# Chunked attention with the values stationary: normalised probabilities are turned and streamed, and the output comes feature-major

### Which function is being tuned?

```python
def chunked_rel_attention(q, k, v, rel_bias):      # chunks of 64 queries, band of 576 keys
    ...
    scores = jnp.einsum("bcqhd,bckhd->bhcqk", qc, kb).astype(jnp.float32) * (dh ** -0.5)
    scores = scores + rel_bias_band(rel_bias).astype(jnp.float32)[None, :, None]
    ...
    probs = jax.nn.softmax(scores, axis=-1).astype(v.dtype)
    out = jnp.einsum("bhcqk,bckhd->bcqhd", probs, vb)
    return out.reshape(b, s, h * dh)

def hybrid_layer(...):
    ...
    oa = chunked_rel_attention(qa, ka, va, rel_bias)
    ob = stick_breaking_attention(qb, kb, vb)
    mixed = jnp.concatenate([rms_norm(oa) * g_a, rms_norm(ob) * g_b], axis=-1) @ w_out
    x = x + gate_mix[:, None, :] * mixed
```

### What does the change do?

The probabilities are multiplied by the reciprocal of their sum before they are turned (scale2, on VectorE), and the turning waits for this. In the values matmuls the operands change places: the values (128 keys x 64 features) are stationary, and the turned probabilities (128 keys x 128 queries) are streamed past them, three matmuls for each block of keys in place of two. The output is 64 features x 512 queries, and ScalarE copies it to SBUF (evac2), where it already stands in the layout that the projection wants. So head_out and the turning of the output at steps 74 to 77 go, and ScalarE and VectorE split the output from SBUF. The squares are made by GpSimd and summed over features by eight matmuls with a column of ones, early in the stick-breaking attention (at its turn NB + 1).

```diff
...
@@ -419,6 +420,10 @@
 
             pair, hh, qt = stick_step(z)[:3]
             return pair * 4 + qt // 4 * 2 + hh
+
+        def out_features(side, pair, half):
+
+            return rows2[:, 2 * pair + half, side * HB:(side + 1) * HB]
 
         def half2_ended(z):
 
@@ -667,7 +672,7 @@
             for c, (u, slot, _, _) in enumerate(SEG["out2"]["rows"]):
                 if c == 0:
                     sp.wait_ge(gate_out, 32)
-                    sp.wait_ge(oa_sq, 8)
+                    sp.wait_ge(oa_sums, 1)
                     sp.dma_start(mix_gate[:, :], bass.AP(gate_rows, 0, [[0, P], [1, D]])).then_inc(mix_gate_in, 16)
                 if c == 4:
                     sp.wait_ge(b_pv, 3 * NB)
@@ -802,11 +807,28 @@
             for c in range(2):
                 split("ffa", None, c)
             pool.wait_ge(w_ready, UN["in2a"] + 2)
+            def add_squares(side, totals, sem_, landed, pairs=range(4)):
+                for n in range(4 * pairs[0], 4 * pairs[-1] + 4):
+                    pair, half, part = n // 4, n % 4 // 2, n % 2
+                    f, total = out_features(side, pair, half)[:, part * 2 * P:(part + 1) * 2 * P], totals[n % 4]
+                    pool.wait_ge(landed, 4 * pair + 2 * half + 2)
+                    if n < 4:
+                        pool.tensor_tensor(total[:, :], f, f, ALU.mult).then_inc(sem_, 1)
+                    else:
+                        pool.wait_ge(sem_, max(2 * n - 4, 4))
+                        pool.tensor_tensor(sq_pair[:, :], f, f, ALU.mult).then_inc(sem_, 1)
+                        pool.wait_ge(sem_, 2 * n - 3)
+                        pool.tensor_tensor(total[:, :], total[:, :], sq_pair[:, :], ALU.add).then_inc(sem_, 1)
+
             for i in range(SEG["in2a"]["n"]):
                 for c in range(2 if i == 0 else 0, SEG["in2a"]["units"]):
                     split("in2a", i, c)
+                    if (i, c) in ((1, 2), (1, 5)):
+                        add_squares(0, sq_a, oa_sq, o_half, [c // 3])
             for c in range(5):
                 split("in2b", 0, c)
+                if c in (2, 4):
+                    add_squares(0, sq_a, oa_sq, o_half, [2 + c // 4])
 
 
         @block.tensor
...
@@ -1331,7 +1352,7 @@
                     term(1, 2, *b_small).then_inc(s_done, 1)
 
             def turn2(z):
-                pe.wait_ge(p_ready, N1 + z + 1)
+                pe.wait_ge(scaled, N1 + z + 1)
                 if z:
                     pe.wait_ge(pt_lo_s, N1 + z)
                 for j in range(step2(z)[3]):
@@ -1343,19 +1364,18 @@
                 v = att2[pair % 2]["v"]
                 if z % 16 == 0:
                     pe.wait_ge(jb_lo, 4 * NJ1 + NL2 * pair + 6)
-                    if pair == 0:
-                        pe.wait_ge(o_done, 4)
                 g = pair * 4 + qt // 4 * 2 + hh
                 if qt % 4 == 0 and g >= 2:
                     pe.wait_ge(o_half, g - 1)
                 pe.wait_ge(pt_lo_s, N1 + z + 1)
-                o = pt[:, hh, (qt % 4) * P:(qt % 4 + 1) * P]
+                o = pt[0:64, hh, (qt % 4) * P:(qt % 4 + 1) * P]
                 for j in range(n):
                     kt = qt - n + 1 + j
-                    pe.matmul(o.rearrange("p (a b) -> p a b", b=64), pT2_hi[:, z % 2, j * P:(j + 1) * P],
-                              v[:, kt, :, hh, :], start=j == 0, stop=False, skip_group_check=True)
-                    last = pe.matmul(o[:, 0:64], pT2_lo[:, z % 2, j * P:(j + 1) * P], v[:, kt, 0, hh, :],
-                                     start=False, stop=j == n - 1, skip_group_check=True)
+                    v_hi, v_lo = v[:, kt, 0, hh, :], v[:, kt, 1, hh, :]
+                    p_hi, p_lo = pT2_hi[:, z % 2, j * P:(j + 1) * P], pT2_lo[:, z % 2, j * P:(j + 1) * P]
+                    pe.matmul(o, v_hi, p_hi, start=j == 0, stop=False, skip_group_check=True)
+                    pe.matmul(o, v_hi, p_lo, start=False, stop=False, skip_group_check=True)
+                    last = pe.matmul(o, v_lo, p_hi, start=False, stop=j == n - 1, skip_group_check=True)
                 last.then_inc(pv_done, 1)
 
             scores2(0)
@@ -1368,6 +1388,14 @@
                     jobs2(0, 1 + z // 16, PLAN_A[1] if z == 0 else [] if z == 1 else PLAN_A[z % 16])
                 if z >= 2:
                     outputs2(z - 2)
+
+            def square_sums(totals, ready, out_ap, done):
+
+                pe.wait_ge(*ready)
+                for r in range(out_ap.shape[1]):
+                    last = pe.matmul(out_ap[:, r:r + 1], totals[r // 2][:, r % 2 * P:(r % 2 + 1) * P],
+                                     ones[:, 0:1], start=True, stop=True)
+                last.then_inc(done, 1)
 
             def scores3(z0):
 
@@ -1396,6 +1424,8 @@
                 pe.wait_ge(b_w, z + 1)
                 if z >= 2:
                     pe.wait_ge(b_ws, z - 1)
+                if z == NB + 1:
+                    square_sums(sq_a, (oa_sq, 28), pt[:, 3, HB - 8:HB], oa_sums)
                 for j in range(nt):
                     last = pe.transpose(pt[:, 2 + z % 2, j * P:(j + 1) * P], stick[:, z % 3, j * P:(j + 1) * P],
                                         ident[:, :])
@@ -1407,7 +1437,7 @@
                 if z % NB in (0, 8):
                     pe.wait_ge(jb_lo, 4 * NJ1 + NL2 * (4 + pair) + (5 if z % NB == 0 and pair else 6))
                     if z == 0:
-                        pe.wait_ge(o_done, 8)
+                        pe.wait_ge(o_half, 16)
                 if qt % 4 == c == 0 and half_of(z) >= 2:
                     pe.wait_ge(o_rows, half_of(z) - 1)
                 pe.wait_ge(b_ws, z + 1)
@@ -1421,10 +1451,7 @@
 
             def turn_mixed(b, bank):
 
-                if b < 8:
-                    half, src = b // 4, rows2[:, :, b % 4 * P:(b % 4 + 1) * P]
-                else:
-                    half, src = b // 4 - 2, rows2[:, :, HB + b % 4 * P:HB + (b % 4 + 1) * P]
+                half, src = b // 4 - 2, rows2[:, :, HB + b % 4 * P:HB + (b % 4 + 1) * P]
                 for r in range(4):
                     last = pe.transpose(bank[:, r * P:(r + 1) * P], src[:, 4 * half + r, :], ident[:, :])
                 last.then_inc(tp_done, 1)
@@ -1443,13 +1470,8 @@
                 last.then_inc(c0_done, 1)
 
             def beside3(s):
-                if 74 <= s < 78:
-                    for b in range(2 * (s - 74), 2 * (s - 73)):
-                        if b < 2:
-                            pe.wait_ge(jb_lo, 4 * NJ1 + NL2 * 8)
-                        else:
-                            pe.wait_ge(tp_lo, TPJ["o2"] + b - 1)
-                        turn_mixed(b, pd[:, 0, b % 2 * HB:(b % 2 + 1) * HB])
+                if s == 74:
+                    pe.sem_inc(tp_done, 8)
                 elif 78 <= s < 94:
                     first_half_row(s - 78)
                 elif 94 <= s < 98:
@@ -1854,7 +1876,16 @@
                     act.wait_ge(pv_done, N1 + z - 1)
                 act.activation(pT2_hi[:, z % 2, 0:n], ptT[:, 0:n], ACT.Copy).then_inc(pt_hi_s, 1)
 
-            for z in range(N2 + 2):
+            def evac2(g):
+                pair, half, hh = g // 4, g // 2 % 2, g % 2
+                act.wait_ge(pv_done, N1 + 16 * pair + 8 * half + 6 + hh + 1)
+                act.activation(out_features(0, pair, half)[64 * hh:64 * hh + 64, :], pt[0:64, hh, :], ACT.Copy)\
+                    .then_inc(o_half, 1)
+
+            for z in range(N2 + 3):
+                g = half2_ended(z - 3)
+                if g is not None:
+                    evac2(g)
                 if 2 <= z < N2 + 2:
                     parts2(z - 2)
                 if 1 <= z <= N2:
@@ -1888,9 +1919,15 @@
                 return (rows2[:, 4 * hf:4 * hf + 4, HB + 64 * head:HB + 64 * head + 64],
                         pt[:, g % 2, :].rearrange("p (r c) -> p r c", c=P))
 
-            def mixed_hi(b, bank):
+            def mixed_hi(b, bank=None):
                 job, half, kt = TPJ["o2"] + b, b // 4 % 2, b // 8 * 4 + b % 4
-                act.wait_ge(tp_done, job + 1)
+                if bank is None:
+                    bank = out_features(b // 8, b % 4, half)
+                    if b == 8:
+                        act.wait_ge(c0_done, 16)
+                    act.wait_ge(o_half, 4 * (b % 4) + 2 * half + 2)
+                else:
+                    act.wait_ge(tp_done, job + 1)
                 act.activation(actT_hi[:, kt, half * HB:(half + 1) * HB], bank, ACT.Copy).then_inc(tp_hi, 1)
 
             def mix_weight_hi(c):
@@ -1906,16 +1943,11 @@
                 act.activation(junk, rows2[:, r, HB:D], ACT.Square, accum_out=ssq[:, 8 + r:9 + r]).then_inc(ob_sq, 1)
 
             def beside3(s):
-                if 2 <= s < 10:
-                    if s > 2:
-                        act.wait_ge(oa_sq, s - 2)
-                    act.activation(oa_junk[:, :], rows2[:, s - 2, 0:HB], ACT.Square,
-                                   accum_out=ssq[:, s - 2:s - 1]).then_inc(oa_sq, 1)
                 if 72 <= s < 76:
```

(57 more changed lines are left out.)

### What did one profiled run look like?

The page is one execution under the profiler, slowest core; times in us unless marked ns, Lnnn a source line. Parts: engine busy times, 40 slices in busy tenths (PEclk is TensorE's granted clock), DMA queues, the critical chain, the costliest instruction groups (busy, mean ns, idle before and its releaser), DMA issues.

```text
span 2634.6 us, 32495 instructions
## 1 busy us (share of the span) xinstructions
PE 2556.0 (97%) x12496; PEld 2120.1 (80%) x12496; DVE 1533.7 (58%) x2345; ACT 793.5 (30%) x1353; POOL 189.3 (7%) x94
## 2 busy tenths in 40 slices
PE   8999999999999999998999999999999999999998
PEld 6777887888888888787888888887788888888886
DVE  6668365444444446656355588888566464646466
ACT  2245041110111011446334465554532121212122
POOL 6303400000000000000222200000000000000000
PEclk9986999999999999998999999998999999999999
DMA  4401603322332234013111001021012121212011
GB/s 123 36 9 64 94 28 96 94 84 80 96 94 83 74 98 127 17 54 111 33 35 35 27 23 33 17 97 41 17 56 65 32 64 32 64 32 66 29 56 72
DMA packets 201576, 157.05 MB, mean 60 GB/s; under 512 B 56184, under 2 KB 176512, under 8 KB 201472
## 3 DMA queue, kind: packets, MB, share of 16 engines
q1 hardware_dynamic: 183344, 124.94, 16.6%
q10 hardware_dynamic: 18128, 30.71, 4.4%
HBM read 147.23 MB, written 11.56 MB: 60 GB/s over the span
## 4 chain that ended last, share of the span: by engine, by line
PE 91%; DVE 5%; ACT 2%; issue 1%; DMA 1%; SPq 0%; ACTq 0%; DVEq 0%
PE pd L818 26%; PE pd L820 26%; PE pd L819 26%; PE pt L1338 1%; PE pd L1385 1%; PE pt L1416 1%; PE pd L1307 1%; PE pt L1400 1%; PE pt L818 1%; PE pt L1355 1%; PE pt L1418 1%; PE pt L838 1%; PE pt L820 1%; PE pt L819 1%; PE pt L1357 1%
## 5 line engine op out<-in xcount | busy, mean ns | idle before, releaser
L818 PE MATMUL pd<-actT_hi,st_hi 128*128 128x512 f32 x1872 | 749.9, 401 | 7.1 <-DVE st_lo L2233 3.7
L820 PE MATMUL pd<-actT_hi,st_lo 128*128 128x512 f32 x1872 | 734.2, 392 | 0.0
L819 PE MATMUL pd<-actT_lo,st_hi 128*128 128x512 f32 x1872 | 733.7, 392 | 0.0
L818 PEld LDWEIGHTS pd<-actT_hi,st_hi 128*128 128x128 f32 x1872 | 354.6, 189 | 78.1 <-ACT evac L1573 4.0
L820 PEld LDWEIGHTS pd<-actT_hi,st_lo 128*128 128x128 f32 x1872 | 354.1, 189 | 76.1
L819 PEld LDWEIGHTS pd<-actT_lo,st_hi 128*128 128x128 f32 x1872 | 354.7, 189 | 66.9
L818 PE MATMUL pd<-mv_hi,hid_hi 128*128 128x512 f32 x864 | 337.8, 391 | 3.5 <-DVE acc L2548 1.5
L819 PE MATMUL pd<-mv_lo,hid_hi 128*128 128x512 f32 x864 | 336.9, 390 | 0.0
L820 PE MATMUL pd<-mv_hi,hid_lo 128*128 128x512 f32 x864 | 336.7, 390 | 0.0
L1704 ACT ACTIVATE mv_hi<-raw 128x1024 fp32r<-128x1024 f32 x54 | 55.9, 1056 | 602.0 <-PE pd L820 478.1
L1573 ACT ACTIVATE evac<-pd 128x1024 f32<-128x1024 f32 x76 | 77.9, 1025 | 452.6 <-PE pd L820 452.6
(11 more groups left out here) (340 smaller groups left out, 3761.4 us busy)
## 6 DMA issues: line engine op xcount, KB each, us to landing
raw<-in_w_ff SPq DMA_DIRECT2D x64, 512.0 KB, 3.9
ada_raw<-in_w_ada ACTq DMA_DIRECT2D x64, 384.0 KB, 3.2
raw<-in_w_up SPq DMA_DIRECT2D x44, 512.0 KB, 3.8
raw<-in_w_in SPq DMA_DIRECT2D x30, 512.0 KB, 3.7
raw<-in_w_down SPq DMA_DIRECT2D x22, 512.0 KB, 3.3
acc<-in_x SPq DMA_DIRECT2D x16, 512.0 KB, 8.6
raw<-in_w_out SPq DMA_DIRECT2D x12, 512.0 KB, 3.4
raw<-in_w_ple_gate SPq DMA_DIRECT2D x8, 512.0 KB, 3.8
```

What stands on the lines that cost most here:

```text
L818: pe.matmul(out_ap, a_hi, b_hi, start=start, stop=False, skip_group_check=check)
L819: pe.matmul(out_ap, a_hi, b_lo, start=False, stop=False, skip_group_check=check)
L820: return pe.matmul(out_ap, a_lo, b_hi, start=False, stop=stop, skip_group_check=check)
```

### How long did it take before?

| What | us |
| --- | --- |
| Median of 3 executions (lowest, highest) | 2643.29 (2640.94, 2649.07) |
| Span of the profiled execution, first to last instruction (no other time of it is given) | 2634.6 |
| TensorE busy, whole span | 2556.0 (97%) |
| VectorE busy, whole span | 1533.7 (58%) |
| ScalarE busy, whole span | 793.5 (30%) |
| Chunked attention, first to last values matmul | 1272.4 to 1521.9 |
| One exponential, 128 x 640 (ScalarE) | 0.827 |
| One bias and maximum, 128 x 640 (VectorE) | 0.824 |
| One pass of head_out, 128 x 256 (VectorE; three for each of 16) | 0.42 |
| Squares of the chunked output, 128 x 512 (ScalarE; 8) | 0.64 |

### What was expected?

TensorE was taken to set the pace in the chunked attention, busy 242.60 of 250 us. The terms -10 - 3 - 3 + 6 summed to -10 us, giving 2633 us, range 2614 to 2656.

### What happened to the run time?

The kernel now needs 0.96% more time.

The changed kernel takes 2666.41 us (median of 4, 2659.97 to 2672.16), the kernel before 2642.11 us (median of 4, 2637.83 to 2649.07): the ratio is 1.0096, 95% interval 1.0071 to 1.0121. The change makes it slower by about 24 us. The profiled span grows by 23.6 us, from 2634.6 to 2658.2.

What follows compares the result with a forecast made beforehand.

Steps and rivals of the forecast that it cites:

- new waits on TensorE: Chunked attention: 64 normalisations on VectorE lengthen each step's chain, uncovered in steps without projection matmuls; 6 us lost.
- Values matmuls: Chunked attention: three matmuls with 64-column loads replace two; a key block falls from 0.22 to 0.18 us, saving about 10.
- The strongest way to be slower: Chunked attention: the 64-column load costs the full 0.104 us, +24 us, about 2657 us; slower by any way 0.19.
- 32 transposes of the output fewer: Later, at the output's turning: 32 transposes leave TensorE, at 0.104 us each, saving 3.3 us, summed as 3.
- 3 us more from the wait and the low clock there: Around the removed output transposes: TensorE waits less for VectorE and spends less time at the low clock, saving 3 us.

### Why was the prediction wrong?

It forecast 2633 us, faster by 10, and the kernel became slower by 24 (2666.41 for 2642.11, ratio 1.0096). The direction was wrong, and not for the reason that it named as the strongest one against it.

**The main cause, which it had no term for.** The step that failed is the new waits on TensorE: the forecast put them at 6 us, all from the normalisation, and put ScalarE's new copy at nothing. TensorE's idle time in the chunked attention rose by 24.4 us (9.6 to 34.0); with the copy moved to the end of ScalarE's step it was 11.9. The copy of the finished output from PSUM moved from VectorE to ScalarE, and the change put it first in ScalarE's step. There it waits for TensorE to end the values matmuls of that head. Behind it in the same queue stands the split of the turned probabilities of the next step, whose input had long been there, and TensorE's next turning needs that split. So at these places TensorE's turning waited through copy, split and low part, and TensorE, with only the next scores to do, stood idle for 0.75 to 2.36 us at a time. With the copy alone moved behind the exponential, the chunked attention fell from 282.0 to 255.0 us and the kernel to 0.9977 of the time before (0.9958 to 0.9997). With nothing but the wait put into the kernel before, that kernel took 1.0068 of its time (1.0042 to 1.0093). The prediction counted work by engine and asked whether an engine had room; ScalarE was busy 110 of 282 us. Room was not the question, but the place in the queue. The kernel's text told it: ScalarE's copy waits on values matmuls that TensorE issues last in its step, while the split behind it waits on a turning that TensorE issues first.

**Values matmuls: saves 10 us.** Right in direction, too large. A 64-column weight load was not in any row; the trace of the changed kernel has the matmuls 0.06 us apart, as estimated, and a block at 0.18 for 0.22. The Trainium skill (TensorE: Matmul & The Clock Gate, "LDWEIGHTS (loading the stationary operand)") lets the load go by columns; the rows agree, though no run separates the shorter load from the 128 streamed columns as what sets the 0.06. But the first block of a step is cheap in the old order too, 0.14 us in place of 0.22. Timeline of TensorE, a step of five blocks, from its first values matmul to the next scores, before:

```profile
1306.34 0.22 PE L1355 MATMUL pt<-v2a,pT_hi 128*128 128x128 f32 x1
1306.40 0.25 PE L1357 MATMUL pt<-v2a,pT_lo 128*128 128x64 f32 x1
1306.48 0.30 PE L1355 MATMUL pt<-v2a,pT_hi 128*128 128x128 f32 x1
...
1307.47 0.49 PE L1307 MATMUL pd<-k_hi2a,q_hi2a 64*128 64x128 f32 x2
```

and in the changed kernel:

```profile
1446.26 0.22 PE L1376 MATMUL pt<-pT_hi,v2a 128*64 128x128 f32 x1
...
1447.25 0.50 PE L1328 MATMUL pd<-k_hi2a,q_hi2a 64*128 64x128 f32 x2
```

That is 1.13 and 0.99 us, so 0.14 for five blocks, 0.028 a block and 6.7 us for 240, if shorter steps save in proportion (not measured). With the copy moved, TensorE's busy time in the chunked attention is 249.34 - 243.12 = 6.2 us below that of before.

**The strongest way to be slower: a full slot for the third matmul, +24 us.** It gave 2657 us, by a mechanism that did not happen: a matmul took 0.06 us and not 0.104. The number is also added up wrong. It put the 24 us on top of the forecast of 2633, which already has the 10 us saved that would then be missing; with its own terms, -3 - 3 + 6 + 24, it is 2667 us, within 1 us of what was measured. That is luck: a near number is no evidence for the story behind it.

**Normalising: 6 us of new waits on TensorE.** It costs nothing that the runs can show. Leaving out the passes changed the chunked attention from 282.0 to 281.9 us, and with the copy moved from 255.0 to 254.8, though it takes 50 us of work from VectorE (0.78 us for each of 64, where the forecast had 0.6). In the steps without projection matmuls TensorE's turnings already waited for the low part of the turned probabilities: 10 such waits of 6.7 us in all before, 16 of 10.1 us with the copy moved, 13 of 8.7 us with the passes left out as well.

**32 transposes of the output fewer, 3 us, and 3 us more from the wait and the low clock there.** The stretch around them went from 22.2 to 21.4 us. TensorE's busy time in it fell from 18.05 to 14.36 us, but VectorE's is 20.22 and 20.00: VectorE sets its end, with the split of the output weights and of the output, which the prediction itself noted would stay. TensorE only waited more, and its granted clock in the stretch was 0.63 in place of 0.77. The term for the low clock went the other way: over the first 6.5 us of the projection that follows, the granted clock was 0.64 in place of 1.00 in these two executions (0.74 in the kernel before with a wait added, so the change is not shown to be the cause).

**The new sums of squares on TensorE were left out of the forecast's sum.** The stick-breaking stretch is longer by 1.8 us (209.2 to 211.0), with TensorE busy all through it. The timeline has the new column sums in 1619.80 - 1618.10 = 1.70 us, eight in the program and 16 in the trace:

```profile
1618.10 1.84 PE L1396 MATMUL pt<-ones,sq_a 128*128 128x1 f32 x16
1619.80 0.31 PE L1430 MATMUL pt<-ident,stick 128*128 128x128 f32 x1
```

0.106 us each, as the 0.104 for such a matmul in the kernel before had it.

Put together for the kernel with the copy moved, by one execution of each: the chunked attention is 3.9 us shorter than before (6.2 us less work on TensorE, 2.3 us more idle time), the stick-breaking stretch 1.9 us longer, the stretch of the transposes 0.7 us shorter and the first half of the projection 1.7 us longer, so 1.0 us saved in all. By the medians it is 6 us (ratio 0.9977), with an interval from 0.8 to 11. So the rest of the change is worth 1 us by the traces and 6 by the medians, where 10 were forecast; the copy's place adds the 27 us that turn this into a loss.

### What carries over to other kernels?

When work moves to another engine, ask first what stands behind it in that engine's queue and when its input comes, and only then whether the engine has room: a wait at the head of an in-order queue is charged to all that follows. An instruction that waits for the end of a step goes behind those that the next step needs. And removing work from an engine gains only where that engine sets the end of the stretch.

### What did the runs show of the hardware that was not expected?

A normalising pass of VectorE over 128 x 640 took 0.55 us by itself and up to 2.0 us while GpSimd worked. Timeline of the changed kernel:

```profile
1436.19 2.38 POOL L765 TENSOR_TENSOR st_lo<-raw,st_hi 128x1024 fp32r<-128x1024 f32 x1
...
1436.93 1.99 DVE L2444 TENSOR_SCALAR prob<-prob,rinv 128x640 f32<-128x640 f32 x1
...
1442.95 0.55 DVE L2444 TENSOR_SCALAR prob<-prob,rinv 128x640 f32<-128x640 f32 x1
```

The slow one begins while GpSimd's pass is under way and ends at 1438.92, 0.35 us after GpSimd's end at 1438.57 (GpSimd's lengths are rough in these profiles). The Trainium skill (SBUF — State Buffer, "Who interferes with whom") says that a VectorE tensor_scalar between SBUF tiles can take the port pair that it shares with GpSimd, and that the later of the two then waits until the first has ended; these rows agree. Here it cost no time, as the kernel without these passes shows (281.9 us for 282.0).
